# Four places for the modulation's weight panels, one block's norm spread otherwise, and squares added in pairs before the norm's matmuls

## The edit

The columns' panels get two more places of 4 KB at 184 KB, beside the two of a weight slot that they had; the first two loads of each group of columns are issued earlier, and the steps are spread otherwise over the projections. In both feed-forwards' last group ScalarE writes its squares in float32, VectorE adds two chunks' squares into one bfloat16 tile behind the down projection that follows the pair, and the norm then needs four matmuls with ones instead of eight (for all four blocks in front of the mixer, for the first three blocks of the end). While that goes on the norm's application has two temporaries instead of four. Block 2's slices of norm 1 stand as 4, 3, 4, 3 and 0 behind the up projections, where they stood as 4, 3, 3, 3 and 1.

```diff
--- before.py
+++ after.py
@@ -285,7 +285,7 @@
 
 
         XT, HT = 0, 64 * KB
-        SQ, TMP, RSTD = 180 * KB, 188 * KB, 196 * KB
+        SQ, SQF, TMP, RSTD = 180 * KB, 184 * KB, 192 * KB, 196 * KB
 
         def xv(kc, blk, n=1):
             return f32(XT + blk * 16 * KB + kc * 2 * KB, 512 * n)
@@ -325,14 +325,37 @@
             bg.extend((blk, f) for f in slices)
 
 
-        nrm = {"n": 0, "t": 0}
-
-        def square(st, blk, kc):
-
-            st[kc] = P.alloc("sq%d" % kc, SQ + kc * KB, KB)
-            act(bf(SQ + kc * KB, 512), xv(kc, blk), AF.Square, [t_x[kc][blk]], [st[kc]])
-
-        def norm_slices(blk, apply, done=None):
+        nrm = {"n": 0, "t": 0, "wide": True}
+
+        adds = []
+
+        def add_pairs():
+            while adds:
+                adds.pop(0)()
+
+        def square(st, blk, kc, paired=False):
+
+            if not paired:
+                st[kc] = P.alloc("sq%d" % kc, SQ + kc * KB, KB)
+                act(bf(SQ + kc * KB, 512), xv(kc, blk), AF.Square, [t_x[kc][blk]], [st[kc]])
+                return
+            add_pairs()
+            i = kc // 2
+            o = SQF + (i % 2) * 4 * KB + (kc % 2) * 2 * KB
+            t = P.alloc("sqf%d" % (kc % 2), o, 2 * KB)
+            act(f32(o, 512), xv(kc, blk), AF.Square, [t_x[kc][blk]], [t])
+            if kc % 2 == 0:
+                st["even"] = t
+                return
+            even = st["even"]
+
+            def add():
+                st[i] = P.alloc("sq%d" % i, SQ + i * KB, KB)
+                tt("dve", bf(SQ + i * KB, 512), f32(o - 2 * KB, 512), f32(o, 512), ALU.add, [even, t], [st[i]])
+
+            adds.append(add)
+
+        def norm_slices(blk, apply, done=None, paired=False):
 
 
             sl = nrm["n"] % 2
@@ -343,9 +366,11 @@
                 for kc in range(k0, k0 + n):
                     square(st["sq"], blk, kc)
 
+            last = 3 if paired else 7
+
             def stats(k0, n):
                 for kc in range(k0, k0 + n):
-                    mm(ps[:, 7, :], onesB[:], bf(SQ + kc * KB, 512), kc == 0, kc == 7, [t_ones, st["sq"][kc]], [t_ps[7]])
+                    mm(ps[:, 7, :], onesB[:], bf(SQ + kc * KB, 512), kc == 0, kc == last, [t_ones, st["sq"][kc]], [t_ps[7]])
 
             def root():
                 r = f32(RSTD + sl * 2 * KB, 512)
@@ -361,16 +386,17 @@
                 out += [(lambda k0=k0: squares(k0, 2)) for k0 in (0, 2, 4, 6)]
                 out += [lambda: stats(0, 4), lambda: (stats(4, 4), root())]
             else:
-                out += [lambda: stats(0, 8), root]
+                out += [lambda: stats(0, last + 1), root]
             out += [(lambda kc=kc: app(kc)) for kc in range(8)]
             return out
 
         def mod_apply(blk, gm_col, t_gm, sh_mod, pool_only=False):
             def f(kc, r, t_r):
-                i = nrm["t"] % 4
+                i = nrm["t"] % (4 if nrm["wide"] else 2)
                 nrm["t"] += 1
-                tv = f32(TMP + i * 2 * KB, 512)
-                t_t = P.alloc("tmp%d" % i, TMP + i * 2 * KB, 2 * KB)
+                to = TMP + (i * 2 if i < 2 else (i - 4) * 2) * KB
+                tv = f32(to, 512)
+                t_t = P.alloc("tmp%d" % i, to, 2 * KB)
                 tt("dve", tv, xv(kc, blk), r, ALU.mult, [t_x[kc][blk], t_r], [t_t])
                 gm = der[:, gm_col + kc:gm_col + kc + 1]
                 sh = modT[:, sh_mod * 8 + kc:sh_mod * 8 + kc + 1]
@@ -588,13 +614,15 @@
 
         pl3 = Place(3, [("a", 2, 0), ("a", 2, 2), ("w", 3)])
 
+        SPARE = 184 * KB
+
         class Columns:
 
 
-            def __init__(self, slot, cols):
+            def __init__(self, offs, cols):
                 self.todo, self.held = list(cols), []
-                for q in range(2):
-                    self.load(R1[2 * slot + q])
+                for off in offs:
+                    self.load(off)
 
             def load(self, off):
                 if self.todo:
@@ -608,9 +636,9 @@
                     return
                 m, c, off, t = self.held.pop(0)
                 col = m * 8 + c
-                t_j = P.alloc("junk", TMP, 4 * KB)
+                t_j = P.alloc("junk", SPARE + 8 * KB, 4 * KB)
                 P.add("dve", lambda e: e.scalar_tensor_tensor(
-                    out=f32(TMP, 1024), in0=f32(off, 1024), scalar=1.0, in1=f32(SQ, 1024), op0=ALU.mult, op1=ALU.mult,
+                    out=f32(SPARE + 8 * KB, 1024), in0=f32(off, 1024), scalar=1.0, in1=f32(SQ, 1024), op0=ALU.mult, op1=ALU.mult,
                     accum_out=colF[:, col - 24:col - 23]), reads=[t, t_cF], writes=[t_j, t_col[col % 2]])
                 if c % 2:
                     tt("dve", modT[:, col - 1:col + 1], colF[:, col - 25:col - 23], vcol(BA + col - 1, 2), ALU.add,
@@ -639,7 +667,7 @@
         F1.up(1, 1, 1)
         for i in range(8):
             F1.up(2 + i // 2, i % 2, 2 + i // 2)
-            tick((0, 0, 0, 4, 3, 3, 3, 1)[i])
+            tick((0, 0, 0, 4, 3, 4, 3, 0)[i])
         later(3, norm1(3))
         for blk in (2, 3):
             need(blk)
@@ -649,35 +677,36 @@
                 tick(3)
         for i in range(3):
             F1.load_pair(4 + i, i)
+        t_cF = P.alloc("crep", SQ, 4 * KB)
+        dma("sp", f32(SQ, 1024), crep_d, [], [t_cF], "crep")
+        cols = Columns([SPARE, SPARE + 4 * KB], [(m, c) for m in (3, 4) for c in range(8)])
         for f in (6, 7):
             for blk in range(NB):
                 F1.up(f, blk, f)
-        t_cF = P.alloc("crep", SQ, 4 * KB)
-        dma("sp", f32(SQ, 1024), crep_d, [], [t_cF], "crep")
         act(f32(SQ, 1024), f32(SQ, 1024), AF.Silu, [t_cF], [t_cF])
-        cols = Columns(3, [(m, c) for m in (3, 4) for c in range(8)])
+        cols.load(R1[6])
+        cols.load(R1[7])
         for i in range(32):
             F1.down(0, 8, i // 4, i % 4)
-            if i % 2 == 1 and i > 3:
+            if i % 7 in (0, 2, 4, 5) and i > 3:
                 cols.step()
+        assert not cols.held
+        F1.load_pair(7, 3)
+        cols0 = Columns([SPARE, SPARE + 4 * KB], [(m, c) for m in (5, 6, 7) for c in range(8)])
         F1.load_w2(8, 8)
         for f in range(8, 16):
             for blk in range(NB):
                 F1.up(f, blk, f - 8)
-                if f in (8, 9):
-                    cols.step()
-                elif f > 10 or blk:
+                if f > 9:
                     cols0.step()
             if f == 9:
-                assert not cols.held
-                F1.load_pair(7, 3)
-                cols0 = Columns(0, [(m, c) for m in (5, 6, 7) for c in range(8)])
+                cols0.load(R1[0])
+                cols0.load(R1[1])
             if f in (11, 13):
                 F1.load_pair(8 + (f - 9) // 2, (f - 9) // 2)
-        cols0.step()
         assert not cols0.held
         F1.load_pair(8, 0)
-        cols = Columns(3, [(8, c) for c in range(8)])
+        cols = Columns([SPARE, SPARE + 4 * KB], [(8, c) for c in range(8)])
         for i in range(32):
             F1.down(8, 8, i // 4, i % 4)
             if i % 3 == 2 and i > 5:
@@ -709,6 +738,7 @@
                 else:
                     tick(n)
 
+            nrm["wide"] = False
             for e, ticks in zip(steps, plan):
                 blk = order[e[1]]
                 if e[0] == "u":
@@ -719,12 +749,14 @@
                     sq = {}
                     for d in range(8):
                         F.down(16, 6, d, blk, nb)
-                        square(sq, blk, d)
+                        square(sq, blk, d, True)
                         behind(ticks[d])
+                    add_pairs()
                     after_down(e[1], blk, sq)
+            nrm["wide"] = True
 
         def norm3(blk, sq):
-            return norm_slices(blk, mod_apply(blk, GMM, t_dr["GMM"], 3, blk >= 2), sq)
+            return norm_slices(blk, mod_apply(blk, GMM, t_dr["GMM"], 3, blk >= 2), sq, True)
 
         def after1(i, blk, sq):
             if i < 2:
@@ -1248,7 +1280,7 @@
             return f
 
         def after2(i, blk, sq):
-            later(blk, norm_slices(blk, final_apply(blk), sq))
+            later(blk, norm_slices(blk, final_apply(blk), sq, True))
 
         t_xh = [[None] * 8 for _ in range(2)]
```

## The computation

```python
def rmsnorm(x, g):
    xf = x.astype(jnp.float32)
    y = xf * lax.rsqrt(jnp.mean(xf * xf, axis=-1, keepdims=True) + EPS)
    return (y * g.astype(jnp.float32)).astype(x.dtype)

def swiglu(h, w1, w3, w2):
    return (jax.nn.silu(h @ w1) * (h @ w3)) @ w2

def block(x, mods, ...):
    m = lambda i: mods[:, i, None, :]          # mods = (silu(c) @ w_ada + b_ada), 9 rows of 1024
    h = rmsnorm(x, norm_ffn1) * (1.0 + m(1)) + m(0)
    x = x + 0.5 * m(2) * swiglu(h, w1_ffn1, w3_ffn1, w2_ffn1)
    h = rmsnorm(x, norm_mix) * (1.0 + m(4)) + m(3)
    mix, s_f, s_b = mixer(h, ...)              # gated linear attention and short convolution
    x = x + m(5) * mix
    h = rmsnorm(x, norm_ffn2) * (1.0 + m(7)) + m(6)
    x = x + 0.5 * m(8) * swiglu(h, w1_ffn2, w3_ffn2, w2_ffn2)
    return x, s_f, s_b
# then y = rmsnorm(x, final_norm)
```

## Baseline

| quantity | value |
|---|---|
| time, median of 3 (range) | 1294.38 us (1294.25 to 1343.89) |
| the profiled execution's own time | 1300.03 us |
| its span on the slowest core (all cores) | 1298.4 us (1283.1 to 1298.4) |
| TensorE matmul busy, slowest core | 1243.0 us (96%) |
| VectorE busy | 578.6 us (45%) |
| ScalarE busy | 388.9 us (30%) |
| GpSimd busy | 173.6 us (13%) |
| mean granted TensorE clock, cores | 0.976 to 0.991 |

### Its profile

The page is one execution under the profiler, slowest core; times in us unless marked ns, Lnnn a source line. Parts: engine busy times, 40 slices in busy tenths (PEclk is TensorE's granted clock), DMA queues, the critical chain, the costliest instruction groups (busy, mean ns, idle before and its releaser), DMA issues.

```text
span 1298.4 us, 18536 instructions; the slowest of 8 cores (1283.1 to 1298.4 us)
## 1 busy us (share of the span) xinstructions
PE 1243.0 (96%) x6276; PEld 564.6 (43%) x6276; DVE 578.6 (45%) x916; ACT 388.9 (30%) x638; POOL 173.6 (13%) x282
## 2 busy tenths in 40 slices
PE   3899999999999999999999999999999999999996
PEld 1344444444344444444444444444444444444444
DVE  3223247344563344766577766311243112432456
ACT  5244100111001244677544445411100111001353
POOL 4012000100001000422434313300001000000000
PEclk8889999999999999999999998899999999999999
DMA  9993724856627110010414225504303121020113
GB/s 212 168 223 65 114 81 146 163 134 177 176 84 123 55 61 23 1 33 26 74 26 102 54 82 98 97 1 78 53 1 66 33 33 33 1 50 1 66 66 130
DMA packets 38684, 104.13 MB, mean 80 GB/s; under 512 B 4416, under 2 KB 11072, under 8 KB 36416
## 3 DMA queue, kind: packets, MB, share of 16 engines
q0 software_dynamic: 19008, 53.72, 24.2%
q1 hardware_dynamic: 19584, 49.23, 11.6%
HBM read 137.76 MB, written 14.68 MB: 117 GB/s over the span
## 4 chain that ended last, share of the span: by engine, by line
PE 84%; DMA 6%; DVE 4%; issue 2%; ACT 2%; POOL 1%; DVEq 0%; ACTq 0%; POOLq 0%; SPq 0%
PE ps L240 84%; DMA sb_arena<-w_ada 3%; DMA sb_arena<-w_adaT 3%; DVE sb_arena L268 2%; ACT sb_arena L253 2%; DVE sb_arena L257 1%; DVE sb_arena L612 1%; POOL sb_arena L237 1%; ACT L253 0%; PE ps L244 0%; POOL sb_arena L257 0%; DVEq L141 0%; POOL sb_arena L262 0%; POOL sb_arena L264 0%; ACTq L141 0%
## 5 line engine op out<-in xcount | busy, mean ns | idle before, releaser
L240 PE MATMUL ps<-sb_arena 128*128 128x512 bf16 (+5 forms) x5840 | 1194.3, 368 | 27.8 <-DVE sb_arena L257 9.2
L240 PEld LDWEIGHTS ps<-sb_arena 128*128 128x128 bf16 (+3 forms) x5840 | 537.6, 99 | 678.2 <-issue 113.3
L253 ACT ACTIVATE sb_arena<-ps 128x512 f32<-128x512 f32 (+3 forms) x281 | 166.3, 599 | 694.5 <-PE ps L240 653.6
L257 DVE TENSOR_TENSOR sb_arena<-sb_arena,ps 128x512 bf16<-128x512 f32 (+1 forms) x208 | 142.8, 687 | 422.1 <-PE ps L240 373.3
L268 DVE SCALAR_TENSOR_TENSOR sb_arena<-ps,sb_der,sb_arena 128x512 f32<-128x512 f32 (+1 forms) x200 | 145.2, 728 | 127.3 <-PE ps L240 127.3
L253 ACT ACTIVATE sb_arena<-sb_arena 128x512 bf16<-128x512 f32 (+3 forms) x194 | 124.1, 662 | 83.6 <-DVE sb_arena L268 69.3
L237 POOL DMA_DIRECT2D sb_arena<-w_ffn x88 | 47.0, 545 | 602.1 <-PE ps L240 518.9
L264 POOL TENSOR_SCALAR sb_arena<-sb_arena,sb_der,sb_modT 128x512 bf16<-128x512 f32 x48 | 46.5, 970 | 251.2 <-DVE sb_arena L257 172.0
L257 DVE TENSOR_TENSOR sb_arena<-sb_arena 128x512 f32<-128x512 f32 (+1 forms) x98 | 63.9, 694 | 33.8 <-ACT sb_arena L253 33.2
L612 DVE SCALAR_TENSOR_TENSOR sb_arena<-sb_arena 128x1024 f32<-128x1024 f32 x48 | 58.5, 1219 | 27.3 <-DMA sb_arena<-w_adaT 27.3
L268 DVE SCALAR_TENSOR_TENSOR sb_arena<-sb_arena,sb_vec 128x512 f32<-128x512 f32 (+1 forms) x72 | 54.8, 780 | 13.0 <-POOL sb_arena L262 7.8
(11 more groups left out here) (46 smaller groups left out, 153.9 us busy)
## 6 DMA issues: line engine op xcount, KB each, us to landing
sb_arena<-w_adaT SPq DMA_DIRECT2D x48, 512.0 KB, 3.6
sb_arena<-w_ffn POOLq DMA_DIRECT2D x44, 512.0 KB, 8.2
sb_arena<-w_ffn POOLq DMA_DIRECT2D x44, 256.0 KB, 9.6
sb_arena<-w_ada POOLq DMA_DIRECT2D x12, 512.0 KB, 31.8
y<-sb_arena SPq DMA_DIRECT2D x24, 256.0 KB, 2.2
sb_arena<-x POOLq DMA_DIRECT2D x4, 1024.0 KB, 10.9
sb_arena<-x SPq DMA_DIRECT2D x4, 1024.0 KB, 16.8
xspill<-sb_arena SPq DMA_DIRECT2D x4, 1024.0 KB, 3.9
```

The lines of the kernel that those rows point to most:

```text
L240: return P.add("pe", lambda e: e.matmul(out, lhsT, rhs, start=start, stop=stop), reads=flat(reads), writes=flat(writes))
L253: return P.add("act", lambda e: e.activation(out=out, in_=in_, func=func, **kw), reads=flat(reads), writes=flat(writes))
L257: return P.add(eng, lambda e: e.tensor_tensor(out=out, in0=in0, in1=in1, op=op), reads=flat(reads), writes=flat(writes))
```

## Expected

TensorE was taken to set the time, busy nearly without a break. Norms 6.0, column breaks 5.1, clock 1.6 and slices 1.5, minus a 2 us charge, make 12.2 us; one microsecond off for other cores gives 1283 us, range 1276 to 1291.

## On the chip

Run time went down by 0.82%.

| quantity | before | after |
|---|---|---|
| time, median | 1294.38 us | 1283.26 us |
| ratio (95% interval) | | 0.9918 (0.9902 to 0.9934) |
| span of the slowest core (all cores) in the profiled execution | 1298.4 us (1283.1 to 1298.4) | 1283.9 us (1274.2 to 1283.9) |
| TensorE busy, slowest core | 1243.0 us | 1232.8 us |
| VectorE busy, slowest core | 578.6 us | 592.7 us |

A forecast was written before the change was run, and what follows sets the result against it.

The forecast's parts named there:

- the main term: Column stage: loads three steps ahead close both TensorE breaks, 5.1 us, and the clock behind the second adds 1.6 us.
- The norms were to bring 4.0 us net: Seven norms (four before the mixer, three at the end): halved ones-matmuls give 6.0 us, minus 2 us charged.
- two breaks of TensorE: Column stage: a late eviction held TensorE 2.25 us, a down projection's result 2.88 us; closing both gives 5.1 us.
- a lowered clock behind the second: Behind the second column break the granted clock was 0.77 over 7 us; 1.6 us more if it goes.
- the charge: Seven norms: 2 us lost to the additions on VectorE, with two temporaries instead of four included.
- VectorE has room: Down projections of 1.3 us: eviction 0.74 us plus half an addition makes 1.1 us, 1.8 where an earlier norm's application falls.
- The forecast's way to a slower kernel: Last down projections: late VectorE holds evictions, TensorE loses 2 us per norm, then clock; about 1303 us; over 2% slower 0.02.
- One slice earlier: Block 2's slices: TensorE waited 2.5 us for GpSimd's last piece; moving one slice earlier gives back about 1.5 us.

## Looking back

### Why the prediction was right, and where it was not

The forecast was 1283 us, and 1283.26 was measured. The sign, the size and the main term held: what made the kernel faster above all is that VectorE no longer waits for the columns' loads (the modulation's weight panels). That the two numbers agree within 0.3 us is luck. The norms were to bring 4.0 us net and brought 2.3, and a part of the mixer that nobody had reckoned with got 2.9 us shorter.

**The column loads: right, and the main cause.** The forecast was that loads three steps ahead would close two breaks of TensorE (2.25 and 2.88 us on the slowest core) and take back a lowered clock behind the second, 6.7 us in all. The clock came back with them: the 496 matmuls behind the second break took 108.9 us before, and 496 matmuls of the unbroken piece after take 107.1. On that core the stretch with all columns went from 332.6 to 325.4 us, 7.1 us. Over the eight cores it went from 327.1 to 334.4 us to 325.4 to 326.1 us. With four places alone, and neither the pairs nor block 2's slices, the kernel took 0.9920 of its time, and this stretch took 325.4 us on every core. With two places, the same new spacing and the same early start it took 0.9979, the stretch 330.4 us in the mean as in the kernel before (330.5), and VectorE waited 26.5 us for loads, as before (27.3). So it is the number of loads under way that closes the breaks, not where the steps stand; whether four places do it with the old spacing was not tried. The single load was no shorter: the median from issue to landing was 3.6 us before and after, and 4.3 with the four places alone. It was the slow ones that counted: before, VectorE waited at 14 of the 48 steps, once for 7.75 us, and that stopped the eviction in line behind the step, and then TensorE. Because such loads fell differently on each core, and the slowest core is the metric, this stretch gave 7.1 us on the slowest core and 4.9 in the mean.

**The matmuls saved in the norms: the size of the charge was wrong.** The forecast took 6.0 us for 28 matmuls fewer and charged 2 us for the additions and the fewer temporaries. With the pairs alone the two stretches that hold all seven norms got shorter by 1.1 and 1.2 us, 2.3 us together, equal on all cores. The charge is 3.7 us and not 2. Two temporaries instead of four cost 0.2 us when they were the only change. The rest goes with the additions and what waits for them; a square took ScalarE 0.63 us in bfloat16 before and in float32 after. The additions with four temporaries were not run. The failed step is "VectorE has room": it was argued from one projection at a time, 1.3 us against 1.1, or 1.8 where an application fell in. The step left out two things. The first addition waits in VectorE's order for a square, 1.38 us, because that square stands in ScalarE's order behind a table load of 1.28 us and the root of the norm before; the evictions (L268) behind the addition wait with it. And behind block 3's later down projections the additions come with the applications of the norm before. The timeline of VectorE and two rows of ScalarE in the kernel after, core 3:

```profile
510.12 1.28 ACT L253 ACT_TABLE_LOAD   x1
...
512.10 1.67 ACT L253 ACTIVATE sb_arena<-sb_arena 128x512 f32<-128x512 f32 x3
513.35 0.69 DVE L257 TENSOR_TENSOR sb_arena<-sb_arena 128x512 bf16<-128x512 f32 x1 [1.38 <-ACT sb_arena L253]
513.96 1.40 DVE L268 SCALAR_TENSOR_TENSOR sb_arena<-ps,sb_der,sb_arena 128x512 f32<-128x512 f32 x2
...
517.40 1.02 DVE L257 TENSOR_TENSOR sb_arena<-sb_arena 128x512 f32<-128x512 f32 x1
518.35 0.74 DVE L268 SCALAR_TENSOR_TENSOR sb_arena<-ps,sb_der,sb_arena 128x512 f32<-128x512 f32 x1
519.01 1.62 DVE L257 TENSOR_TENSOR sb_arena<-sb_arena 128x512 bf16<-128x512 f32 x2
520.55 0.74 DVE L268 SCALAR_TENSOR_TENSOR sb_arena<-ps,sb_der,sb_arena 128x512 f32<-128x512 f32 x1
521.21 2.25 DVE L257 TENSOR_TENSOR sb_arena<-sb_arena 128x512 f32<-128x512 f32 x3
```

The last evictions start 1.6 and 2.2 us apart where a projection takes 1.3. ScalarE's square must wait for the eviction, and ScalarE's next work, a copy that the mixer's first matmuls need, stands behind the square. So TensorE gives back most of what it saved there as waits for ScalarE, 1.10 and 1.28 us (none and 0.31 before). At the end of the kernel it gives back some in two new waits for VectorE, the second of them for the last addition itself:

```profile
1237.14 6.23 PE L240 MATMUL ps<-sb_arena 128*128 128x512 bf16 x28 [0.47 <-DVE sb_arena L268]
...
1244.60 0.38 PE L240 MATMUL ps<-sb_arena,sb_onesB 128*128 128x512 bf16 x1 [0.59 <-DVE sb_arena L257]
```

These chains are read from the trace; that the temporaries alone don't bring them is shown by the run in which they were the only change. The forecast's way to a slower kernel (VectorE waits for squares in order, and the evictions stand behind it) named this path rightly but priced it at over 2 us for each norm; it was 0.5 us (3.7 over seven).

**Block 2's slices: the size near, half of it by the step that was argued.** One slice earlier was to take 1.5 us off TensorE's wait for GpSimd. TensorE's stretch there fell from 13.0 to 11.8 us, and its waits in it from 2.9 to 2.2 us in the mean of the cores; on the slowest core, from which it was argued, only from 2.46 to 2.06 + 0.16. The other 0.5 us is the matmuls between the waits, which took less time; the slices don't explain that. With the slices as the only change the time was 0.9993 (0.9974 to 1.0012), too little to tell from nothing.

**Not foreseen: the mixer.** A part of it that the change leaves alone was 2.9 us shorter. One wait of TensorE for VectorE accounts for 1.9 us of that: 2.6 us in the kernel before and with the slices alone, 0.7 us with the pairs alone, the places alone (four or two), the temporaries alone and all together, each time on all eight cores. Two VectorE instructions take 4.0 us in the slow case and 2.42 in the fast one, with two GpSimd instructions beside them that begin 0.05 or 0.35 us later. The order of instructions there is the same in all these kernels. On one and the same chip the kernel with the slices alone had the slow case and the whole change the fast one, so it seems to go with the program and not with the chip; there is one trace of each. The times fit: with the slices alone nothing was gained, and with the temporaries alone or with two places, which close no break, 3.6 and 2.5 us. The trace doesn't say what moves the start; before the slow case VectorE stands idle for 0.2 us that the profile calls issue. The Trainium skill, SBUF — State Buffer, section "Who interferes with whom", says that a VectorE instruction with two SBUF inputs contends with a GpSimd instruction that reads SBUF, and that the order of issue decides who waits. The rows of the two cases agree that one holds the other up: VectorE's pair is 1.6 us longer in one case, GpSimd's 0.7 us longer in the other (2.53 and 3.20 us). They don't show who wins by the order: in the slow case VectorE's instruction started 0.05 us ahead of GpSimd's and was the one that took 3.14 us.

**Left open.** The whole change measured 0.9918 and, in a second measurement, 0.9872; the first lies inside the wide interval of the second (0.9816 to 0.9927), so they don't contradict each other. The same kernel took 1283.3 us in the first and 1275.8 in the second. A part of that is TensorE's clock in the norms at the end of the mixer. The rest of the mixer with these norms took 98.8 and 98.7 us in the mean in the first measurement, before and after the change, and 95.3 or 95.4 us in every trace taken later. The busy times by stretch, with TensorE busy all the time in both; first the kernel after in the first measurement, core 1, then in the second, core 3 (columns: us; busy PE, PEld, DVE, ACT, POOL with counts; clock, DMA share, GB/s):

```profile
760.00:780.00 20.00, 20.00 (x89) 8.86 (x88) 13.93 (x22) 11.80 (x18) 6.10 (x7) 0.95 0.29 54
780.00:800.00 20.00, 20.00 (x90) 8.89 (x89) 14.47 (x24) 12.06 (x19) 8.65 (x11) 0.96 0.64 100
```

```profile
760.00:780.00 20.00, 20.00 (x94) 9.05 (x93) 13.90 (x22) 11.55 (x19) 8.38 (x11) 1.00 0.30 54
780.00:800.00 20.00, 20.00 (x94) 9.07 (x93) 11.20 (x17) 12.04 (x18) 9.90 (x16) 1.00 0.87 132
```

What sets that clock was not tried. Nor was a form of the pairs whose additions come where VectorE is free.

### What to carry to other kernels

Look for an engine that works in order and waits for a load in front of the evictions of a matmul stage. Its idle row, 27 us for loads here, is a risk for TensorE even when TensorE's own breaks there sum to 5 us, and it differs from core to core: two more places for loads, with a new spacing of the steps, cured it, and the new spacing with two places did not. When matmuls are traded for work on a half idle engine, don't compare busy shares or a single step. Lay the engine's queue out over the densest stretch, here eight projections with the applications of the norm before, follow what else waits behind it in order, and look what each new instruction itself has to wait for.

### What the runs showed of the hardware

Two elementwise instructions of VectorE took 2.42 or 4.0 us beside the same two of GpSimd, as GpSimd's began 0.35 or 0.05 us behind them, and TensorE's wait behind them was 0.7 or 2.6 us, alike on all eight cores. A change of that size somewhere else in a kernel can come from such a meeting and should be looked for in the stretches that the change doesn't touch. TensorE's granted clock was 0.95 and 0.96 for 40 us in one measurement and 1.00 in another, in the same stretch of the same kernel, with TensorE busy without a break in both.
